# Expert results scattered by float32 products instead of three bfloat16 parts

**Profiler page.** One profiled execution on the slowest core, in us unless ns is written; L12 is line 12 of the kernel. 1 busy time (PEld: TensorE's weight loads), 2 busy tenths in 40 slices (PEclk: granted clock), 3 DMA queues, 4 the chain that ended last, 5 costly groups with the idle time before them and its releaser, 6 DMA issues.

```text
span 909.4 us, 16780 instructions
## 1 busy us (share of the span) xinstructions
PE 827.1 (91%) x7355; PEld 556.5 (61%) x7355; DVE 331.7 (36%) x682; ACT 175.7 (19%) x339; POOL 16.2 (2%) x21
## 2 busy tenths in 40 slices
PE   2999998989999999999898679989899999989866
PEld 2788667578799664564454344789765565546424
DVE  1155554723513534433432230141434433433224
ACT  3122412212213111111111031130311111111103
POOL 0000000011100000000000000000000000000000
PEclk9999999999999999999999898999899999999989
DMA  9999679282598899999999999641479999999991
GB/s 345 339 317 355 238 235 360 101 292 95 147 413 283 325 392 355 381 422 413 414 419 414 417 386 388 274 186 46 148 301 362 349 415 417 417 415 418 416 368 48
DMA packets 88795, 291.54 MB, mean 321 GB/s; under 512 B 10937, under 2 KB 14095, under 8 KB 72335
## 3 DMA queue, kind: packets, MB, share of 16 engines
q1 hardware_dynamic: 77872, 284.31, 80.4%
q10 hardware_dynamic: 10847, 6.11, 2.2%
HBM read 288.31 MB, written 2.10 MB: 319 GB/s over the span
## 4 chain that ended last, share of the span: by engine, by line
PE 74%; DMA 16%; SPq 3%; DVE 2%; ACT 2%; issue 2%; ACTq 1%; DVEq 0%
PE psum L1245 17%; DMA scratch<-in_w_exp_up 11%; PE psum L1171 6%; PE psum L1235 6%; PE psum L1263 6%; PE psum L823 5%; PE psum L779 5%; PE psum L882 5%; DMA ring<-in_w_exp_up 4%; PE psum L1274 4%; PE psum L1372 3%; PE psum L944 3%; PE psum L1382 3%; SPq L673 1%; DMA ring<-in_w_mod 1%
## 5 line engine op out<-in xcount | busy, mean ns | idle before, releaser
L1245 PE MATMUL psum<-ring,scratch 128*32 128x512 f32 (+2 forms) x592 | 144.4, 647 | 19.9 <-DMA scratch<-in_w_exp_up 10.3
L1245 PE MATMUL psum<-scratch 128*32 128x512 f32 (+2 forms) x464 | 142.5, 621 | 9.7 <-DMA ring<-in_w_exp_up 9.7
L1245 PEld LDWEIGHTS psum<-ring,scratch 128*32 128x32 f32 (+2 forms) x592 | 42.6, 128 | 87.8 <-issue 87.8
L1235 PE MATMUL psum<-scratch 128*128 128x128 f32 x768 | 91.5, 278 | 2.7 <-DVE scratch L2272 2.7
L1235 PEld LDWEIGHTS psum<-scratch 128*128 128x128 f32 x768 | 89.3, 195 | 2.8 <-issue 2.8
L1245 PEld LDWEIGHTS psum<-scratch 128*32 128x32 f32 (+2 forms) x464 | 39.7, 129 | 61.4 <-issue 61.3
L1274 PEld LDWEIGHTS psum<-scratch 128*128 128x128 bf16 x528 | 50.0, 98 | 22.4 <-issue 16.9
L1274 PE MATMUL psum<-scratch 128*128 128x256 bf16 x528 | 61.4, 273 | 0.0
L823 PE MATMUL psum<-hT,ring 128*128 128x256 f32 x256 | 57.5, 382 | 1.8 <-DVE hT L1896 1.3
L1171 PE MATMUL psum<-hT,ring 128*128 128x128 f32 x512 | 58.1, 275 | 0.3 <-issue 0.3
L1171 PEld LDWEIGHTS psum<-hT,ring 128*128 128x128 f32 x512 | 57.6, 192 | 0.9 <-issue 0.9
(11 more groups left out here) (307 smaller groups left out, 894.4 us busy)
## 6 DMA issues: line engine op xcount, KB each, us to landing
ring<-in_w_mod SPq DMA_DIRECT2D x46, 1024.0 KB, 7.8
scratch<-in_w_exp_down SPq DMA_DIRECT2D x38, 1024.0 KB, 20.5
ring<-in_w_exp_gate SPq DMA_DIRECT2D x35, 1024.0 KB, 16.1
ring<-in_w_exp_up SPq DMA_DIRECT2D x35, 1024.0 KB, 18.2
scratch<-in_w_exp_gate SPq DMA_DIRECT2D x29, 1024.0 KB, 13.4
scratch<-in_w_exp_up SPq DMA_DIRECT2D x29, 1024.0 KB, 15.3
ring<-in_w_exp_down SPq DMA_DIRECT2D x22, 1024.0 KB, 10.5
ring<-in_w_in_even SPq DMA_DIRECT2D x10, 1024.0 KB, 7.2
```

The lines of the kernel that those rows point to most:

```text
L1235: last = mm(bank[b][:, k * P:(k + 1) * P], hrow[:, t, half * 4 + k, :], Pm[:, t, :], start=(t == 0), stop=(t == 1))
L1245: last = mm(bank[0][i * m:(i + 1) * m, :], xg[:, k, i * m:(i + 1) * m], w[e][:, k, :, :], start=(k == 0), stop=(k == KT - 1))
```

**Old kernel.**

| | before |
|---|---|
| time, median of 3 runs | 913.9 us (912.98 to 915.3) |
| the profiled execution's own time | 911.21 us |
| its span | 909.4 us |
| TensorE (PE) busy | 827.1 us (91%) |
| VectorE (DVE) busy | 331.7 us (36%) |
| ScalarE (ACT) busy | 175.7 us (19%) |
| chain that ended last | PE 74%, DMA 16%, SPq 3%, DVE 2%, ACT 2% |
| read from HBM | 288.31 MB, 319 GB/s over the span |
| scatter by bfloat16 parts, L1274 | 61.4 us busy on PE, 528 products |

**Computes.**

```python
gates = jnp.sum(jax.nn.one_hot(ids, N_EXPERTS, dtype=jnp.float32) * wts[..., None], axis=1)
hid = jax.nn.silu(jnp.einsum("nd,edf->nef", x, w_g)) * jnp.einsum("nd,edf->nef", x, w_u)
y = jnp.einsum("nef,efd->nd", hid * gates[:, :, None].astype(x.dtype), w_d)
...
x = x + g2 * hier_moe(...)
```

**Modification.** All passes scatter as the last one did: 8 products of the float32 rows with a float32 0/1 matrix. The three-part buffer, VectorE's four splitting steps of each pass and their semaphore are gone. The same is done in the loop over further passes, which is entered only if an expert has more tokens than its slots hold.

```diff
-            def scatter():
-                for k in range(KT):
-                    for j in range(3):
-                        last = mm(bank[4 + k // 2][:, (k % 2) * T:(k % 2 + 1) * T], y3[:, j, k, :], ohT,
-                                  start=False, stop=True, skip_group_check=True)
-                return last
-
-            def scatter_last(half):
+            def scatter(half):
                 for k in range(4 * half, 4 * half + 4):
-                    last = mm(bank[4 + k // 2][:, (k % 2) * T:(k % 2 + 1) * T], yr[:, k, :], ohT_last,
+                    last = mm(bank[4 + k // 2][:, (k % 2) * T:(k % 2 + 1) * T], yr[:, k, :], ohT,
                               start=False, stop=True, skip_group_check=True)
                 return last
+
+            def scatter_pass(n):
+                pe.wait_ge(S.m_yr0, n)
+                pe.wait_ge(S.m_yr1, n)
+                scatter(0)
+                scatter(1)
...
                     if q > 0:
-                        pe.wait_ge(S.m_yr1, n)
-                        scatter()
+                        scatter_pass(n)
...
-            def split(step):
-                if step == 1:
-                    return V.tensor_tensor(yr, yr, y3[:, 0, :, :], ALU.subtract)
-                if step == 3:
-                    return V.tensor_tensor(y3[:, 2, :, :], yr, y3[:, 1, :, :], ALU.subtract)
-                return V.tensor_copy(y3[:, step // 2, :, :], yr)
...
-                    if more:
-                        V.tensor_scalar(ohT, pgT, 0.0, None, ALU.is_gt)
-                    else:
-                        V.tensor_scalar(ohT_last, pgT, 0.0, None, ALU.is_gt).then_inc(S.m_v, 1)
+                    V.tensor_scalar(ohT, pgT, 0.0, None, ALU.is_gt).then_inc(S.m_v, 1)
...
-                    if more:
-                        weighted_rows().then_inc(S.m_v, 1)
-                        dve.wait_ge(S.m_yr0, n + 1)
-                        for step in range(3):
-                            dve.wait_ge(S.m_v, parts_of(n) + 1 + step)
-                            split(step).then_inc(S.m_v, 1)
-                        dve.wait_ge(S.m_v, parts_of(n) + 4)
-                        split(3).then_inc(S.m_yr1, 1)
-                    else:
-                        weighted_rows().then_inc(S.m_yr1, 1)
+                    weighted_rows().then_inc(S.m_yr1, 1)
```

More of the change, by code:

```diff
@@ L307, in __init__ @@
         self.f_pe = sem(f"f_pe{l}")
-        self.f_v = sem(f"f_v{l}")
         self.f_vpre = sem(f"f_vpre{l}")
@@ L447, in build @@
         Pm = part(3072, (NB, 2 * CAP))
-        ohT = scratch[:, 10144:10144 + T // 2].bitcast(BF16)
-        ohT_last = part(10272, (T,))
+        ohT = part(10272, (T,))
         PG = part(3328, (NB, 2 * CAP))
@@ L452, in build @@
         sqm = part(4640, (KT, T))
-        y3 = scratch[:, 4640:4640 + 3 * D // 2].bitcast(BF16).rearrange("p (s k n) -> p s k n", s=3, k=KT)
         R0 = 6688
@@ L607, in chunk_full @@
             return slot_of(c)
-        def parts_of(n):
-            return 4 * n - 3 * (n // NPASS)
         block = ctx.enter_context(nc.Block())
@@ L1326, in moe_experts @@
                     experts_down(1, share, [slot_of(d) for d in downs]).then_inc(S.used, nd)
-                pe.wait_ge(S.m_v, parts_of((l + 1) * NPASS - 1) + 1)
+                pe.wait_ge(S.m_v, (l + 1) * NPASS)
                 for half in range(2):
                     pe.wait_ge([S.m_yr0, S.m_yr1][half], (l + 1) * NPASS)
-                    scatter_last(half).then_inc(S.t_fin, 1)
+                    scatter(half).then_inc(S.t_fin, 1)
             def moe_further(l):
@@ L1353, in moe_further @@
                         pe.wait_ge(f.f_dve, i * 5 + 5)
-                        scatter().then_inc(f.f_pe, 1)
+                        scatter(0)
+                        scatter(1).then_inc(f.f_pe, 1)
                     mm(bank[0][:, 0:16], zeros[:, 512:640], zeros[:, 0:16], start=True, stop=True).then_inc(f.f_end, 1)
@@ L2409, in moe_further @@
                         dve.wait_ge(f.f_pe, i * 6 + 6)
-                        weighted_rows().then_inc(f.f_v, 1)
                         dve.wait_ge(f.f_act, i * 4 + 4)
[L2412 to L2416, removed]
+                        weighted_rows().then_inc(f.f_dve, 1)
                     dve.wait_ge(f.f_end, 1)
```

**Forecast.** The saturated weight stream was taken to bound most of the kernel; 1.8 us before saturation plus 0.9 us after the last weights gave 2.7 us a layer, 5.4 us for two, trimmed to about 5: 909.0 us, range 906.0 to 912.6.

**Outcome.** The kernel now needs 0.6% more time.

The kernel became slower: 918.57 us (median of 20 runs, 913.54 to 923.23) against 915.21 us for the kernel before (20 runs, 906.49 to 933.82). The ratio is 1.006, 95% interval 1.0039 to 1.0081; of 915.21 us that is 5.5 us, between 3.6 and 7.4. The ratio is taken over fast runs alone, so it is not the quotient of the two medians. The span of the profiled execution grew from 909.4 to 916.8 us.

What follows compares the result with a forecast made beforehand.

Steps and rivals of the forecast that it cites:

- the price of the new scatter: Scatter on TensorE: 8 float32 products would take 1.85 us, against 2.73 us for 24 bfloat16 products.
- TensorE saves about 0.9 us in each of 22 passes: Scatter of every pass: the shorter float32 form frees TensorE, some 20 us in all.
- Most of the 20 us cannot arrive: From about 370 us in layer 0: the weight stream is saturated at 419 GB/s, so savings there become waiting.
- at last for 18.00 us: Saturated stretch: TensorE waits for weights, the last wait put at 18.00 us.
- Two scatters of each layer lie ahead of the last such release: Before saturation, slots come free at TensorE's pace; two shorter scatters move the weight stream up about 1.8 us a layer.
- 2.7 us a layer: Gain per layer: about 1.8 us from the earlier weight stream plus 0.9 us from the scatter after the last weights.
- VectorE's splitting off the path: VectorE's splitting steps go, but lie under the next pass's gate and up products, off the path.
- The way given to the other side: Each layer's last pass: longer low clock costs products about 2 us more than the scatter gives back; slower by over 0.3%: 0.05.

**Why the prediction was wrong.**

The main cause of the outcome: the float32 scatter of a pass holds TensorE for 3.65 us, the three-part one for 2.73 us, and these 0.92 us are paid three times in each layer of 12 passes, where TensorE sets the pace: about twice among the early scatters, which hold up the release of weight slots (the buffers that are loaded again once their products are done), and once behind the last weights. The expert stages of the two layers grew by 3.41 and 3.50 us, 6.9 us in the profiled executions, against 3.6 to 7.4 us by the timed ratio; three times 0.92 us is 2.8 us of that in each layer, and most of the rest (0.51 and 0.79 us) is the gate and up products of the last pass running slower, for a reason that stays open. That the length is enough was shown by a kernel with four bfloat16 products a block in place of three, VectorE's splitting untouched: its scatter took 3.60 us and its stages grew by 3.41 and 3.04 us (920.37 us, ratio 1.0092).

The step that failed is the first, the price of the new scatter. The prediction put it at 1.85 us, 0.9 us less than the three-part one: "the last pass already shows the new form: 8 float32 products in 1.94 us". In the chain, the last pass's scatter read `533.61 1.94 PE psum L1281 x8`, and its x8 was taken for eight products. It counts records, and a float32 product leaves two of them, each with a weight load. The row holds four products, one half of the last scatter; the other half runs beside VectorE's first additions and so isn't in the chain. The rows of that one line in the kernel before, by operation, would have told (duration in ns min/median/max, first and last start; the first is the list of its records over layer 0's last pass, the second the group of both layers with busy time and mean ns of one):

```profile
L1281 PE MATMUL psum<-scratch x16: 379/379/483, 533.5 to 536.9; 128*128 128x256 f32 x16
```

```profile
L1281 PE MATMUL psum<-scratch 128*128 128x256 f32 x32 | 7.4, 386 | 0.0
```

The code issues 8 products in a layer's last pass and 16 in both layers. So there are two records a product, 3.4 us lie between the first start and the last, and a product costs 7.4 / 16 = 0.46 us. Against 2.73 / 24 = 0.114 us for a bfloat16 product of the same shape that is four to one, so three bfloat16 products are cheaper than one in float32, by 0.92 us in eight blocks. The Trainium skill says in "FP8 and Floating Point Precision", under TensorE Precision Notes, that true float32 takes four passes through the array. The trace agrees: 3.65 us for 8 products against 2.73 us for 24, which is 0.456 against 0.114 us.

Point by point:

- "TensorE saves about 0.9 us in each of 22 passes": wrong in sign. It loses 0.92 us in each, 20.2 us in all.
- "Most of the 20 us cannot arrive", since the weight stream is saturated from about 370 us: right, and it also holds for a loss. With float32 only in the seven passes whose scatters fall in that stretch the time was 910.96 us, ratio 0.9997, and the stages were within 0.2 us of before. Over the change, 20.2 us of longer scatters met waits for expert weights that fell from 29.6 to 21.9 us, and gate and up products that got 5.2 us shorter in all; those of the pass before the last in the first layer took 8.80 us before, with the granted clock at 0.83 from 490 to 500 us, and 7.11 us after, with it at 1.00.
- TensorE waits "at last for 18.00 us": misread. 18.00 us is the last transfer from its issue; TensorE did other work for more than half of it, and its longest single wait for weights was 8.5 us. The sum does not use the 18.00 us.
- "Two scatters of each layer lie ahead of the last such release", and one after the last weights: the count fits. The weights landed 1.97 and 1.78 us later, about two scatters, and the last scatter added 0.92 us. With float32 in only the four scatters of passes 1, 2, 3 and 11 the landing moved as far, by 1.96 and 1.91 us, and the stages grew by 3.44 and 2.24 us; which two of the three early ones count was not separated.
- 2.7 us a layer, had the scatter taken 1.85 us: right in kind, too large. With two bfloat16 products a block the scatter took 1.85 us, and the stages shrank by 1.88 and 1.98 us (906.68 us, ratio 0.9953). The landing moved by 1.5 us and not 1.8, and the products behind it ran 0.4 to 0.5 us longer. By that ratio 913.9 us would have become 909.6, inside the forecast's range: it was the price of the scatter that failed, not the account of where it is paid.
- VectorE's splitting off the path: right. 84.4 us of its work went, and the stages were as long (230.52 and 230.76 us) as with four bfloat16 products and the splitting in place (230.52 and 230.30 us).
- The way given to the other side, a lower clock that lasts further into the last pass, was not the main cause. The waits together became shorter; the last of each layer grew, from 8.4 to 9.2 us, and the products behind it took 0.51 and 0.79 us longer, 1.3 of the 6.9 us. They took 0.53 and 0.41 us longer in the faster kernel with two products a block as well, so this part did not decide the sign. That its 917 us lies near the measured 918.57 us is chance.

**What to carry to other kernels.**

Count the products of a group in the code and divide the busy time by that; the count beside a row is of records, and a row of the chain may hold one part of a step. Price a swap of data types by rows of both types with the same shape: here 0.456 against 0.114 us, so that splitting into three parts pays on TensorE, and VectorE's part of it is free where it lies off the path. A step that recurs counts only where its engine sets the pace, and that holds for a loss as for a gain: 7 of 11 scatters could grow for nothing, and the other 4 brought most or all of it.

**What the runs showed of the hardware.**

The same gate and up products behind a long wait for weights took 8.33 to 9.71 us over twelve stages of six kernels, and scatters made longer or shorter do not sort it. At full granted clock such products of four experts took 7.00 us in an early pass of the kernel before. That spread, up to 1.4 us a layer, is one and a half times the 0.92 us by which a scatter changed, and what sets it stayed open. It has to be taken apart from a change before a stage's length is read.
